# Two of three gate weight groups loaded after the last transposing DMA; in the first layer, scalings, expansions and y pieces moved to other engines

**Profiler page.** How to read it: one execution, slowest core, us unless ns; L and a number is a source line. 1 busy time by engine, 2 the same in 40 slices (tenths; PEclk the granted TensorE clock), 3 DMA queues, 4 the chain that set the end, 5 groups by cost and what they waited for, 6 DMA issues and landing times.

```text
span 2759.3 us, 39791 instructions; the slowest of 8 cores (2746.7 to 2759.3 us)
## 1 busy us (share of the span) xinstructions
PE 2663.4 (97%) x14004; PEld 1305.8 (47%) x14004; DVE 1192.4 (43%) x1935; ACT 729.5 (26%) x1236; POOL 393.7 (14%) x622
## 2 busy tenths in 40 slices
PE   5798999999999999999989999999999999999998
PEld 3463444444455444444446544444445644444443
DVE  5456331324636613233464752332344473323146
ACT  4435633010334410101253431011023252010103
POOL 6303100000200300000152220000011031000001
PEclk8999999999999999999999999999999999999999
DMA  7748735221443872321363476222124384232203
GB/s 195 167 134 140 138 66 91 39 31 24 74 100 109 135 107 38 47 39 16 92 205 85 93 127 94 39 31 39 16 47 94 104 126 74 31 54 39 31 16 122
DMA packets 331916, 224.05 MB, mean 81 GB/s; under 512 B 180624, under 2 KB 289996, under 8 KB 330956
## 3 DMA queue, kind: packets, MB, share of 16 engines
q0 software_dynamic: 129280, 103.69, 24.8%
q1 hardware_dynamic: 97686, 86.29, 10.8%
q10 hardware_dynamic: 104758, 31.53, 6.0%
HBM read 231.53 MB, written 35.13 MB: 97 GB/s over the span
## 4 chain that ended last, share of the span: by engine, by line
PE 88%; issue 3%; SPq 2%; POOL 2%; ACTq 1%; DMA 1%; ACT 1%; DVE 1%; POOLq 0%; DVEq 0%
PE bank L349 76%; PE bank L503 7%; SPq L316 2%; PE bank L424 2%; PE bank L444 2%; PE bank L445 2%; ACTq L944 1%; DMA x_sb<-x 1%; POOL rsd L1175 1%; DVE x_sb L740 1%; POOL hb L1193 0%; DMA toe<-toe_scratch 0%; POOL hbA L1193 0%; PE bank L484 0%; PE bank L359 0%
## 5 line engine op out<-in xcount | busy, mean ns | idle before, releaser
L349 PE MATMUL bank<-hT,ring 128*128 128x512 bf16 x5632 | 1225.4, 379 | 0.0
L349 PEld LDWEIGHTS bank<-hT,ring 128*128 128x128 bf16 x5632 | 550.9, 98 | 663.6
L871 DVE TENSOR_TENSOR act<-t,bank 128x512 bf16<-128x512 f32 x352 | 242.1, 688 | 914.3 <-PE bank L349 894.5
L349 PE MATMUL bank<-wd,act 128*128 128x512 bf16 x2816 | 619.4, 380 | 3.6 <-DVE act L871 3.6
L740 DVE TENSOR_TENSOR x_sb<-x_sb,bank 128x512 f32<-128x512 f32 x640 | 435.8, 686 | 321.1 <-PE bank L349 248.0
L1147 ACT ACTIVATE t<-bank 128x512 f32<-128x512 f32 x352 | 209.6, 596 | 1307.6 <-PE bank L349 1285.8
L349 PEld LDWEIGHTS bank<-wd,act 128*128 128x128 bf16 x2816 | 275.9, 98 | 337.0 <-issue 6.1
L503 PE MATMUL bank<-w_out_sb,hT 128*128 128x512 bf16 x1024 | 231.6, 387 | 18.8 <-ACT hT L1035 18.7
L349 PE MATMUL bank<-w_ag,hT 128*128 128x384 bf16 x1024 | 183.1, 339 | 7.4 <-DVE yst L641 7.4
L1239 POOL DMA_DIRECT2D ring<-w_gate_up x88 | 77.1, 890 | 780.9 <-PE bank L349 780.6
L503 PEld LDWEIGHTS bank<-w_out_sb,hT 128*128 128x128 bf16 x1024 | 100.8, 100 | 142.5 <-issue 30.8
(11 more groups left out here) (136 smaller groups left out, 1479.7 us busy)
## 6 DMA issues: line engine op xcount, KB each, us to landing
ring<-w_gate_up POOLq DMA_DIRECT2D x88, 512.0 KB, 7.6
toe<-toe_scratch SPq DMA_DIRECT2D x96, 256.0 KB, 2.9
wd<-w_down POOLq DMA_DIRECT2D x12, 1536.0 KB, 11.5
out<-ost SPq DMA_DIRECT2D x32, 512.0 KB, 2.9
x_sb<-x SPq DMA_DIRECT2D x20, 512.0 KB, 5.7
w_ag<-w_in POOLq DMA_DIRECT2D x4, 1536.0 KB, 28.3
x_sb<-x POOLq DMA_DIRECT2D x12, 512.0 KB, 30.6
w_uvz<-w_in POOLq DMA_DIRECT2D x8, 768.0 KB, 23.4
```

The lines of the kernel that those rows point to most:

```text
L349: ins = e.matmul(out, a, b, start=(n == 0), stop=(n == len(pairs) - 1))
L871: e.tensor_tensor(out=act[:, f - f0, j * NT:(j + 1) * NT], in0=tt_[n % 2][:], in1=bank[BK("up", s, l, f, j)][:], op=ALU.mult).then_inc(BK. ...
```

**Timings so far.**

| what | us |
|---|---|
| kernel, median of 3 runs (lowest to highest) | 2767.63 (2762.62 to 2768.08) |
| the profiled execution, its own time | 2760.9 |
| its span on the slowest core | 2759.3 |
| spans of the 8 cores | 2746.7 to 2759.3 |
| TensorE busy | 2663.4 (97%) |
| first layer, `ag`: its first matmul to its last | 34.23 to 108.56 |
| first layer, start of the convolution on TensorE | 125.95 |
| TensorE busy in 52 to 70 / in 70 to 93 | 12.52 of 18 / 14.85 of 23 |
| 16 matmuls of `ag` (L349) without a wait just before / after the 3.60 wait at 82.67 | 2.76 / 4.44 |
| last block's y pieces: SyncE's 24 issues / GpSimd's 8 issues | 18.39 / 4.47 |
| first layer, `out_proj`: TensorE busy in 231 to 257, granted clock, DMA share | 14.06 of 26, 0.88, 1.33 |
| a transposing DMA at 238.75, time in ScalarE's queue | 11.10 |
| first matmul that reads the ring, in the first layer | 286.5 |

**Task.**

```python
h = rms_norm(x, norm1_g[l])                 # x * rsqrt(mean(x*x) + eps) * g
z = h @ w_in[l]                             # 1024 -> 1792: a, gate, u, v, z
ya = conformer_conv(za, ...)                # a * sigmoid(gate), causal conv of width 31, LN, silu, @ w_pw
yb = spatial_gating(zb, ...)                # gelu, LN(v), 128x128 causal mixing, times u
yc = multiscale_pool(zc, ...)               # trailing means minus the token, small matmuls
x = x + jnp.concatenate([ya, yb, yc], axis=-1) @ w_out[l]
h = rms_norm(x, norm2_g[l])
gate, up = jnp.split(h @ w_gate_up[l], 2, axis=-1)      # 1024 -> 2 x 2816
x = x + (jax.nn.silu(gate) * up) @ w_down[l]
```

**Modification.**

1. In every layer GpSimd loads ring group 0 where it loaded all three; groups 1 and 2 are issued after the waits for the transposing DMAs of blocks 8 to 15, ahead of the first down weights.
2. In the first layer of the first sequence: all 16 scalings are on ScalarE, each one block behind the square (`hb_on_act` is true for every block of sequence 0); GpSimd keeps the power alone. All four quarters of each tap expansion are on VectorE, one in each of the 16 steps; the writes of the Toeplitz groups come after steps 4, 8, 12 and behind the loop. Of the y pieces of block groups 0 to 2, GpSimd issues the second half, SyncE the first. The first two Toeplitz loads come ahead of the last group's y pieces. The load of the u, v, z weights goes to the very start of GpSimd's queue, behind x.

```diff
@@ -255,6 +255,8 @@
     d_wo = Count(nc, "dma_wo", values, 16 * 3)
     d_wf = [Count(nc, "dma_wfold%d" % i, values, 16) for i in range(2)]
     d_p = [Count(nc, "dma_p%d" % i, values, 16 * (16 if i < NJ - 1 else 8)) for i in range(NJ)]
+    d_pq = [Count(nc, "dma_p_first%d" % i, values, 16 * 8) for i in range(NJ - 1)]
+    d_p0 = [Count(nc, "dma_p_lead%d" % i, values, 16 * 8) for i in range(NJ - 1)]
     d_ph = Count(nc, "dma_p_half", values, 16 * 8)
     d_ct = [Count(nc, "dma_ct%d" % i, values, 16 * 16) for i in range(NJ)]
     d_toe = [Count(nc, "dma_toe%d" % i, values, 16) for i in range(NTOE)]
@@ -294,7 +296,7 @@
         return 8 if tag[0] == 2 else 4
 
     def hb_on_act(tag, tc):
-        return tc % 2 == 1
+        return tag[1] == 0 or tc % 2 == 1
 
     def conv_at(s, l, j, kind, i):
         table = CONV_AT_FIRST if s == 0 and l == 0 else CONV_AT
@@ -431,7 +433,11 @@
             i = group("cv", s, l, n)
             if n == 0:
                 for j in range(NJ):
-                    e.wait_ge(d_p[j].sem, d_p[j].at(s, l))
+                    if s == 0 and l == 0 and j < NJ - 1:
+                        e.wait_ge(d_p0[j].sem, d_p0[j].at(s, l))
+                        e.wait_ge(d_pq[j].sem, d_pq[j].at(s, l))
+                    else:
+                        e.wait_ge(d_p[j].sem, d_p[j].at(s, l))
                 e.wait_ge(d_ph.sem, d_ph.at(s, l))
                 e.wait_ge(gp_.sem, gp_.at("pad", s, l))
             for half in range(2):
@@ -632,7 +638,10 @@
         def glu(s, l, tc):
             j, q = tc // 4, tc % 4
             if q == 0:
-                if j >= 2:
+                if j >= 2 and s == 0 and l == 0:
+                    e.wait_ge(d_p0[j - 2].sem, d_p0[j - 2].at(s, l))
+                    e.wait_ge(d_pq[j - 2].sem, d_pq[j - 2].at(s, l))
+                elif j >= 2:
                     e.wait_ge(d_p[j - 2].sem, d_p[j - 2].at(s, l))
                 elif j == 0 and prev_of(s, l) is not None:
                     e.wait_ge(pe_.sem, pe_.at("dn", *prev_of(s, l), LASTC, NTC - 1, 1))
@@ -817,9 +826,8 @@
                 if first and tc < 2:
                     for n in ((8,), (10, 12))[tc]:
                         taps_put(1, n)
-                if first and tc < 13 and tc != 6:
-                    n = tc if tc < 6 else tc - 1
-                    expand(n // 3, n % 3)
+                if first:
+                    expand(tc // 4, tc % 4)
                 if first and tc == 6:
                     pv_put(1)
             for j in range(NJ):
@@ -1036,21 +1044,8 @@
                              scale=pvc(l, PV_LNG + c), bias=pvc(l, PV_LNB + c)).then_inc(
                     BK.free("act", "YA", s, l, j, c), 1)
 
-        def expand(r):
-            if r == 0:
-                e.wait_ge(dv_.sem, dv_.at("stg0"))
-                e.wait_ge(dv_.sem, dv_.at("bank", "ck", 0, 12))
-            elif r == 1:
-                e.wait_ge(gp_.sem, gp_.at("stg1"))
-            elif r >= 2:
-                e.wait_ge(d_tw[r % 2].sem, d_tw[r % 2].at(r - 2))
-            e.activation(out=stg[r % 2][96:128, :, :, 96:128],
-                         in_=ck[0][96:128, :, 24 * r:24 * r + 24].rearrange("p (s t) g -> p g s t", t=32),
-                         func=AF.Copy).then_inc(ac_.up("xp", r), 1)
-
         def toe_write(r):
-            e.wait_ge(dv_.sem, dv_.at("xp", r, 2))
-            e.wait_ge(ac_.sem, ac_.at("xp", r))
+            e.wait_ge(dv_.sem, dv_.at("xp", r, 3))
             e.dma_start(out=toe_d[0, 6 * r:6 * r + 6].rearrange("n p c -> p n c"),
                         in_=stg[r % 2][:].rearrange("p (n g) s t -> p n (g s t)", g=4)).then_inc(
                 d_tw[r % 2].up(r), 16)
@@ -1082,16 +1077,18 @@
             if first:
                 sq_first(s, 0)
                 sq_first(s, 1)
+                hb_act(t1, 0)
+                sq_first(s, 2)
                 hb_act(t1, 1)
-                sq_first(s, 2)
                 sq_first(s, 3)
+                hb_act(t1, 2)
+                taps_put(1)
                 hb_act(t1, 3)
-                taps_put(1)
                 sq_first(s, 4)
                 taps_put(3)
                 taps_put(5)
                 sq_first(s, 5)
-                hb_act(t1, 5)
+                hb_act(t1, 4)
             for tc in range(NTC):
                 sig(s, l, tc)
                 if by_dma(t1) and tc < 3:
@@ -1100,21 +1097,23 @@
                     nt = tc + (6 if first else 7)
                     if nt < NTC:
                         sq_first(s, nt)
-                        if hb_on_act(t1, nt):
-                            hb_act(t1, nt)
+                    if first and nt - 1 < NTC:
+                        hb_act(t1, nt - 1)
+                    if not first and nt < NTC and hb_on_act(t1, nt):
+                        hb_act(t1, nt)
                 if first and tc < 2:
                     for n in ((7, 9), (11,))[tc]:
                         taps_put(n)
-                if first and tc in (2, 5, 9, 12):
-                    expand((2, 5, 9, 12).index(tc))
-                if first and tc in (3, 6, 10, 13):
-                    toe_write((3, 6, 10, 13).index(tc))
+                if first and tc in (4, 8, 12):
+                    toe_write(tc // 4 - 1)
                 if tc == 14:
                     prep_s(s, l)
                     if s == 0 and not late_fold(s, l):
                         prep_w(s, l)
             if s == 0 and not late_fold(s, l):
                 fold_w(s, l)
+            if first:
+                toe_write(3)
             for j in range(NJ):
                 uvz(s, l, j)
             ya_put(s, l, 0)
@@ -1215,6 +1214,12 @@
                 e.dma_start(out=wpl[64 * h:64 * h + 64, m, 64 * h:64 * h + 64], in_=w_pool_d[l, g]).then_inc(
                     d_wpl.sem, 16)
 
+        def y_quarter(s, l, j, b):
+            e.wait_ge(dv_.sem, dv_.at("bank", "a", s, l, 4 * j + 3))
+            if b == 2:
+                d_pq[j].up(s, l)
+            y_pieces(e, j, (b,), d_pq[j].sem)
+
         def y_half(s, l):
             e.wait_ge(dv_.sem, dv_.at("bank", "a", s, l, NTC - 1))
             d_ph.up(s, l)
@@ -1255,6 +1260,7 @@
         e.tensor_copy(out=identb[:], in_=identF[:]).then_inc(gp_.up("identb"), 1)
         for tc in range(4, NTC):
             x_load(e, 0, tc)
+        load_win_uvz(0, 0)
         e.memset(stg[1][:].rearrange("p g s t -> p (g s t)").bitcast(F32), 0.0).then_inc(gp_.up("stg1"), 1)
         e.memset(mhalf[:], -0.5).then_inc(gp_.up("mhalf"), 1)
         e.memset(onesb[:], 1.0).then_inc(gp_.up("onesb"), 1)
@@ -1267,19 +1273,15 @@
             t1 = (1, s, l)
             pr = prev_of(s, l)
             if pr is None:
-                for tc in range(0, 4, 2):
+                e.memset(pbuf[:, 0, :], 0.0).then_inc(gp_.up("pad", s, l), 1)
+                for tc in range(NTC):
                     rstd(t1, tc)
-                    rstd(t1, tc + 1)
-                    e.wait_ge(gp_.sem, gp_.at("rstd", t1, tc))
-                    e.tensor_scalar(out=hb_of(t1, tc)[:], in0=x[:, tc, :], scalar1=rsd[:, 1, tc:tc + 1], scalar2=None,
-                                    op0=ALU.mult).then_inc(gp_.up("hb", t1, tc), 1)
-                load_ws(s, l)
-                e.memset(pbuf[:, 0, :], 0.0).then_inc(gp_.up("pad", s, l), 1)
-                for tc in range(4, 9):
-                    hb_scale(t1, tc)
-                load_win_uvz(s, l)
-                for tc in range(9, NTC):
-                    hb_scale(t1, tc)
+                    if tc == 5:
+                        load_ws(s, l)
+                    if tc in (9, 10, 13, 14):
+                        y_quarter(s, l, (tc - 9) // 4, 2 + (tc - 9) % 4)
+                y_quarter(s, l, 2, 2)
+                y_quarter(s, l, 2, 3)
             else:
                 e.wait_ge(pe_.sem, pe_.at("dn", *pr, LASTC, NTC - 1, 1))
                 e.memset(pbuf[:, 0, :], 0.0).then_inc(gp_.up("pad", s, l), 1)
@@ -1307,7 +1309,7 @@
                             channel_multiplier=-1).then_inc(gp_.up("wsT", s, l), 1)
             y_half(s, l)
             if pr is None:
-                e.wait_ge(ac_.sem, ac_.at("xp", 3))
+                e.wait_ge(dv_.sem, dv_.at("xp", 3, 3))
                 e.wait_ge(d_p[NJ - 1].sem, d_p[NJ - 1].at(s, l))
                 e.wait_ge(d_ph.sem, d_ph.at(s, l))
                 load_pw(s, l)
@@ -1322,14 +1324,15 @@
             load_g(t2)
             e.wait_ge(d_ct[0].sem, d_ct[0].at(s, l))
             e.wait_ge(d_ct[1].sem, d_ct[1].at(s, l))
-            for fp in range(NRING):
-                load_ring(s, l, fp)
+            load_ring(s, l, 0)
             for tc in range(NTC):
                 rstd(t2, tc)
                 if tc in (2, 6):
                     ln_scale("lna", lna, s, l, tc // 4 + 2)
             for tc in range(8, NTC):
                 e.wait_ge(d_h[tc % 8].sem, d_h[tc % 8].at(t2, tc))
+            for fp in range(1, NRING):
+                load_ring(s, l, fp)
             load_wd(s, l, 0)
             nx = next_of(s, l)
```

(9 more changed lines are left out.)

**Predicted.** TensorE's waits in the first layer's a/gate stage and in the output projections were taken as the bound; 14 (a/gate) + 3 (Toeplitz) + 7 and 3 (output projections) - 1 (late groups) = 26 us off 2767.6, about 2742 us, range 2729 to 2756.

**After the run.** The edit saved 1.5% of the run time.

The changed kernel takes 2724.44 us against 2767.86 us before: the ratio is 0.9848, with a 95% interval of 0.9829 to 0.9867, so 1.5% faster, 43 us by the medians and 42 us by the ratio. The two profiled executions differ by a little less, 2760.9 and 2722.85 us, 38 us; what follows divides these 38. In one run of the changed kernel, and in one or two of each set of the kernel before and of two of the experiments, the cores of a die ran at a lower clock: the ratios and intervals leave these runs out, the medians do not.

A forecast was written before the change was run, and what follows sets the result against it.

The forecast's parts named there:

- the term for the output projections: Output projections, where ScalarE is held behind transposing DMAs: 6 us back in the first layer, 1 us clock, 3 us over the others.
- 1 us of clock: Output projection: 1 us gained from the clock, beside the 6 us of wait expected back in the first layer.
- 3 us over the three other passes: Output projections after the first layer: 3 us expected back of three TensorE waits that sum to 8.3 us.
- The a/gate stage: First layer: scalings moved from GpSimd to ScalarE shorten TensorE's waits and the slow matmuls after them, 14 us gained.
- VectorE's four quarters of the tap expansion: First layer's a/gate stage: VectorE at 3.2 us per block nearly ties with TensorE and takes some gain back.
- The Toeplitz loads: First layer: issuing Toeplitz loads earlier saves most of TensorE's 3.6 us wait for them, 3 us gained.
- Group 1 of the ring late: Gate/up: groups 1 and 2 issued a few us in, group 1 needed at 27.7 us; 1 us of new wait.
- The loss of 48 us: Strongest way to slower: group 1 lands 12 us late in every layer, 48 us against 26 gained, giving 2790 us.

**Why the prediction was wrong.**

The forecast was 2742 us, 26 us faster; measured were 2724.44 us, 43 us faster, below the forecast's range, which began at 2729 us.

**Main cause of the outcome.** Six ring loads of 512 KB each (in SBUF) ran while ScalarE's queue issued the transposing DMAs of the second norm. On the slowest core these took up to 4.5 us in the queue, 11.1 us in the first layer, where 1.23 us is what most of them take after the change; ScalarE stood behind them and evicted late, TensorE waited 18.7 us in four layer passes and then ran at the lower clock for some us. With two loads there and four later, these waits of the output projections go (one of 4.06 us for the same reason stays in a stage that was not changed): with this part alone the kernel took 2736.01 us against 2767.73, and the four output projections 230.0 us instead of 256.7. Small loads issued in the same number at the old place, with the real ones late, kept the gain (2739.38 us), so it is the bytes and not GpSimd's time. The Trainium skill (DMA: Bandwidth & Descriptors, section "Issuing engines are not separate DMA queues") says that DMAs started by the scalar, sync or gpsimd engine run on the same 16 DMA engines and interleave; the traces agree: in the second layer pass before, with the ring loads on GpSimd's queue and the transposing DMAs on ScalarE's, four transposing DMAs landed within 0.2 us of a ring load each, 9.8 to 12.7 us after their issue, where most take 2.8 us after the change.

**The step that failed: the size of the term for the output projections.** The forecast gave 6 us of the first layer's 10.4 us wait, 1 us of clock, and 3 us over the three other passes, 10 in all. It took the wait apart into a part that would go and a part that other traffic would keep. Measured: 12.8 us in the first pass and 5.1, 4.5 and 4.4 in the others, 26.8 in all. Two things were missed. The waits went entirely, although the 1.5 MB load of the convolution taps stayed in the first pass: a transposing DMA issued 0.4 us ahead of it still took 9.5 us to land, but only 1.23 us in ScalarE's queue. And each pass also paid in slow matmuls: behind each of the three later waits (3.15, 2.65 and 2.50 us) 43 of them took 11.13 us where 9.3 would do. The sum of the waits and four times that 1.8 us is 25.9 us, and could have been read from the kernel before; the forecast set the clock once, at 1 us.

**The a/gate stage: right in mechanism and in size.** Scaling on ScalarE was to give 14 us; the stage from its first matmul went from 73.2 to 59.0 us, 14.2. VectorE's four quarters of the tap expansion, which were to take some of the gain back, did not bind: TensorE's remaining waits from 50 to 97 us are 3.6 us for ScalarE's scalings, and these wait for GpSimd's powers (5.7 us in three waits), which stand behind its y pieces, and not for VectorE.

**Not foreseen: a later start.** The load of the u, v, z weights at the head of GpSimd's queue moved a fill 2.6 us later. VectorE's cast took 5.04 instead of 1.52 us and ended with that fill, and TensorE's first matmul came at 17.1 instead of 14.2 us. The Trainium skill (SBUF — State Buffer, section "SBUF: two separate sides") says that VectorE in a two-port mode and GpSimd take a shared port pair under an exclusive lock, for the whole instruction. The traces agree in that the cast ends 0.1 to 0.3 us after the fill in both kernels, and again with the load back at its old time, where it took 2.40 us; that a lock holds it is not shown, as no run took the fill away. With the load back at its old time the first matmul came at 14.2 us, but the kernel took 2725.27 us, the same: the a/gate stage then took 62.3 us instead of 59.0, since y pieces issued behind that load landed only after up to 20.0 us and VectorE, and TensorE behind it, waited for them.

**The Toeplitz loads: no gain.** 3 us were expected of loading two tiles earlier. The waits for them in the first layer were 0.4 to 3.6 us on the eight cores before and are 0.7 to 3.4 us after, so nothing was gained. The stage from the u, v, z columns to the output projection took 105.4 us instead of 103.1, but with the late ring loads alone, and this stage as before, it took 105.7: so the 2.3 us are within the spread between executions, and no cost of the change is shown in them.

**Group 1 of the ring late: 1 us expected, none measured.** In the second pass its loads are issued 8.9 us into gate and up (935.97 against 927.04 us); on the eight cores and in all four passes they had landed 17.5 to 22.5 us into it, ahead of the need at 27.7 us, and TensorE nowhere waits for the ring. From the first ring matmul of the last pass to the end both kernels take 455.6 us. The loss of 48 us that late groups might have cost did not come up.

**Sum.** Expected 14 + 3 + 7 + 3 - 1 = 26. By the traces the stages give 14.2 - 2.3 + 12.8 + 14.0 - 2.7 = 36.0, as a sum of medians over the cores, and the spans of the slowest cores lie 38 us apart. The timed runs are 42 to 43 us apart. The trace of the kernel before is an execution of 2760.9 us, below its timed runs of 2762.6 to 2768.1 us, and its first three stages are 2.9 us shorter than those of the kernel with the late ring loads alone, in which they are unchanged; that can be most of the 4 to 5 us between the two counts.

**What to carry to other kernels.**

A queue that issues DMAs and also feeds an engine's evictions stalls that engine when long loads are under way while it issues, so bulk weight loads are to be timed against the latency of such DMAs, also where they come from another engine's queue. When a wait of TensorE is priced, add the slow matmuls behind it, once for each wait: 1.8 us here behind a wait of 3.15. An issue moved to an engine's idle start is not free when another engine's work ends with that engine's; put back, it was not free either, as small transfers that a later step waits for stood behind it. And two traces differ by 2 to 3 us in a stage that no edit touched, so a stage's gain of that size needs a second trace.

**What the runs showed of the hardware.**

A transposing DMA of 128x1024 bf16 took 1.23 us in the queue and landed in 2.8 us with the DMA engines lightly loaded. Under six ring loads, over the eight cores, it took up to 4.8 us in the queue and landed in up to 14.3 us; with a 1.5 MB load of the taps as well, up to 11.1 and 19.8 us. Other loads do the same: in the a/gate stage of the second layer pass one transposing DMA took 9.60 us in the queue before and 10.23 us after, while w_out and smaller weights loaded, and TensorE stood 4.36 and 4.06 us, through ScalarE and VectorE. Loads with 64 instead of 1024 bytes in a piece, in the same number, cost GpSimd the same 3.52 us for four, but the output projections stayed at 57.3 us in three of the four passes and grew by 0.4 us in the first. Pieces of 24 KB issued behind three loads of 512 and 768 KB on the same queue took up to 20.0 us to land, against 6.9 us at most on the same core with these loads issued 39 us earlier.
